# Two-block forward pass on one core: one load for the pool weights, an earlier expert chunk, and the combination's small operations on other engines

**Profiler page.** How to read it: one execution, slowest core, us unless ns; L and a number is a source line. 1 busy time by engine, 2 the same in 40 slices (tenths; PEclk the granted TensorE clock), 3 DMA queues, 4 the chain that set the end, 5 groups by cost and what they waited for, 6 DMA issues and landing times. The chain is left out here.

```text
span 2136.4 us, 42337 instructions
## 1 busy us (share of the span) xinstructions
PE 1976.3 (93%) x17799; PEld 1047.0 (49%) x17799; DVE 938.8 (44%) x1811; ACT 378.6 (18%) x628; POOL 295.3 (14%) x387
## 2 busy tenths in 40 slices
PE   6999978998899999999899986899989999999998
PEld 4545543443243443434343433345676568884443
DVE  3933453332232332323232325375564465546564
ACT  3410331111011111111111104233133210000000
POOL 1000002222122222222222221001220000000000
PEclk9999979999899999999999998999997999999999
DMA  9523868999999999999999998400101402224441
GB/s 367 206 81 134 301 236 359 414 412 424 425 424 424 424 424 424 425 425 422 424 424 422 420 421 309 143 0 1 46 21 41 168 18 100 79 79 167 158 183 53
DMA packets 123716, 557.00 MB, mean 261 GB/s; under 512 B 16114, under 2 KB 19286, under 8 KB 74322
## 3 DMA queue, kind: packets, MB, share of 16 engines
q1 hardware_dynamic: 114032, 536.21, 62.4%
q0 software_dynamic: 8256, 16.83, 2.1%
q10 hardware_dynamic: 1282, 1.75, 0.2%
HBM read 542.53 MB, written 16.92 MB: 262 GB/s over the span
## 5 line engine op out<-in xcount | busy, mean ns | idle before, releaser
L1440 PE MATMUL ps<-W,x_modulated 128*32 128x512 f32 x2640 | 323.8, 614 | 35.8 <-DMA W<-in_w_gu 25.0
L1572 DVE TENSOR_SCALAR gate<-ps 128x256 f32<-128x256 f32 x77 | 32.7, 424 | 534.9 <-PE ps L1444 534.9
L1440 PEld LDWEIGHTS ps<-W,x_modulated 128*32 128x32 f32 x2640 | 91.4, 111 | 221.7 <-issue 159.5
L1440 PE MATMUL ps<-W_high,x_modulated 128*32 128x512 f32 x1376 | 173.1, 611 | 15.3 <-DMA W_high<-in_w_gu 12.7
L1532 ACT ACTIVATE sig<-gate 128x256 f32<-128x256 f32 x81 | 33.8, 417 | 828.1 <-DVE gate L1572 789.7
L1456 PE MATMUL ps<-W,hidden_turned 128*32 128x256 f32 x2736 | 163.8, 383 | 0.0
L1998 PE MATMUL ps<-turned_rows,W 128*128 128x512 f32 x336 | 148.3, 600 | 6.7 <-PEq L132 6.4
L1456 PEld LDWEIGHTS ps<-W,hidden_turned 128*32 128x32 f32 x2736 | 101.8, 111 | 61.2 <-issue 18.6
L3047 PE MATMUL ps<-turned_rows,W 128*128 128x256 f32 x512 | 116.4, 380 | 2.3 <-PE ps L3047 2.2
L1370 POOL DMA_INDIRECT x_rows<-moe_xn,rows_idx x81 | 108.1, 1334 | 69.1 <-POOL rows_idx L1376 66.5
L3204 PE MATMUL ps<-W,mix_room 128*128 128x512 f32 x256 | 115.2, 593 | 1.7 <-PEq L2353 1.5
(11 more groups left out here) (606 smaller groups left out, 2765.6 us busy)
## 6 DMA issues: line engine op xcount, KB each, us to landing
W<-in_w_gu SPq DMA_DIRECT2D x139, 1024.0 KB
W<-in_w_down SPq DMA_DIRECT2D x71, 1024.0 KB
W_high<-in_w_gu SPq DMA_DIRECT2D x69, 1024.0 KB
W_high<-in_w_down SPq DMA_DIRECT2D x35, 1024.0 KB
W<-in_mlp_w SPq DMA_DIRECT2D x32, 1024.0 KB, 6.2
W<-in_w_ada SPq DMA_DIRECT2D x12, 2048.0 KB, 9.1
turned_rows<-in_w_gu SPq DMA_DIRECT2D x24, 1024.0 KB
h<-in_w_gu SPq DMA_DIRECT2D x24, 1024.0 KB
```

Of the source, the lines that this page charges most:

```text
L1440: last = pe.matmul(gu_out(j), xs[:, kk, :], quarter(ex.view(n), j), start=kk == 0, stop=False)
L1572: dve.tensor_scalar(gate[:], gu_bank[:, 0:256], SWIGLU_LIMIT, None, ALU.min).then_inc(gated, 1)
```

**Timings so far.**

- time, median of 3 runs: 2140.54 us (2138.15 to 2142.18)
- profiled execution: 2138.15 us, span 2136.4 us
- mean granted TensorE clock: 0.961
- TensorE matmul busy: 1976.3 us, 93%
- VectorE, ScalarE, GpSimd busy: 938.8, 378.6, 295.3 us
- DMA over the span: 262 GB/s; in slices 9 to 23 of 40 it moves 412 to 425 GB/s

**Reference program.**

```python
# first block, mixer: p = modulate(rmsnorm(x, norm_mix_w), ...) @ w_in;  pool_in = the last 512 columns of p
# first block, experts: per token the sum over its top 4 of 32 experts
gu = xblk @ w_gu[e] + b_gu[e]
gate, up = jnp.split(gu, 2, axis=-1)
gate = jnp.minimum(gate, SWIGLU_LIMIT)
up = jnp.clip(up, -SWIGLU_LIMIT, SWIGLU_LIMIT)
act = (up + 1.0) * gate * jax.nn.sigmoid(SWIGLU_ALPHA * gate)
return act @ w_down[e] + b_down[e]
...
def rmsnorm(x, w):
    var = jnp.mean(xf * xf, axis=-1, keepdims=True)
    return (xf * lax.rsqrt(var + EPS) * w.astype(jnp.float32)).astype(x.dtype)
...
# x = rmsnorm(x + experts' sum, final_norm_w) leaves the first block, and the second begins with
h = rms_norm(x, norm_mix_pre[l])
proj = (h @ w_in[l]).astype(f32)
```

**Change tried.** Four edits. The pool weights come in one DMA with one semaphore, and TensorE waits for it before `project(0)`. Chunk 18 is loaded at the end of the first phase, as soon as the last store of `moe_xn` has landed, and chunks 19 to 21 no longer wait for the first gathered rows. In the combination the mean values move from GpSimd to VectorE, and the copy of tile 2 (`keep`) from ScalarE to GpSimd. TensorE's sums over the planes run half by half (bank outside, plane inside), so that they wait for both planes first.

```diff
--- before.py
+++ after.py
@@ -239,9 +239,9 @@
         dlof, dhif = (sb(n, [P, TT * TOPK]) for n in ("dest_lo_f", "dest_hi_f"))
         tabf, one_row = sb("tabf", [P, E_ + 3]), sb("one_row", [P, E_])
 
-        c_in, vec_in, vec_in_2, gk_in, const_in, r_in, v_in, inv_in, bg_in = (sem(n) for n in (
-            "c_in", "vec_in", "vec_in_2", "w_gk_in", "const_in", "w_r_in", "w_v_in", "pool_inv_in", "b_gate_in"))
-        slot_in, pool_in = [sem(f"slot_in_{s}") for s in range(4)], [sem(f"w_pool_in_{p}") for p in range(4)]
+        c_in, vec_in, vec_in_2, gk_in, const_in, r_in, pool_in, v_in, inv_in, bg_in = (sem(n) for n in (
+            "c_in", "vec_in", "vec_in_2", "w_gk_in", "const_in", "w_r_in", "w_pool_in", "w_v_in", "pool_inv_in", "b_gate_in"))
+        slot_in = [sem(f"slot_in_{s}") for s in range(4)]
         x_in = [sem(f"x_in_{i}") for i in range(NT)]
         res_in = sem("residual_in")
         c_turn, c_cols, sig_done, narrow_done, v_turn, v_cols, v_zero, gk_zero = (sem(n) for n in ("c_turn", "c_cols", "sig_done", "narrow_done", "v_turn", "v_cols", "v_zero", "w_gk_zero"))
@@ -302,8 +302,7 @@
             for t in range(4):
                 load(t, w_ada(t))
             sp.dma_start(w_r, w_cols(a["w_in"], *W_IN["r"])).then_inc(r_in, 16)
-            for p in range(4):
-                sp.dma_start(w_pool_in[:, 2 * p:2 * p + 2, :], w_cols(a["w_in"], *W_IN["pool"])[:, 2 * p:2 * p + 2, :]).then_inc(pool_in[p], 16)
+            sp.dma_start(w_pool_in, w_cols(a["w_in"], *W_IN["pool"])).then_inc(pool_in, 16)
             for q in range(4):
                 sp.dma_start(inv[q], a["const_pool_inv"][0, q:q + 1, :].to_broadcast([P, T])).then_inc(inv_in, 16)
             sp.dma_start(wp, a["w_pool"][0].rearrange("g c d -> c g d")).then_inc(inv_in, 16)
@@ -376,6 +375,7 @@
             sp.wait_ge(xm[0], 32)
             sp.wait_ge(xm[1], 16)
             sp.wait_ge(xn_last, 16)
+            ex.load(sp, 18)
             sp.wait_ge(h_out, 16 * (TT - 1))
             sp.wait_ge(h_last, 16)
 
@@ -585,8 +585,6 @@
                 for kk in range(lo, hi):
                     if j == 0:
                         pe.wait_ge(modx, 2 * kk + 2)
-                        if kk % 2 == 0:
-                            pe.wait_ge(pool_in[kk // 2], 16)
                     last = pe.matmul(ps[j % 2][:, 0:n], lhs(kk), rhs(kk), start=kk == 0, stop=kk == KD - 1)
                 if hi == KD:
                     last.then_inc(pj, 1)
@@ -739,6 +737,7 @@
             ada(3)
             spread(3)
 
+            pe.wait_ge(pool_in, 16)
             project(0)
             pe.wait_ge(r_in, 16)
             for kk in range(KD):
@@ -1343,8 +1342,7 @@
         @block.sync
         def _(sp):
             first_in = w.first["in2"]
-            sp.wait_ge(x_first, 16)
-            for n in range(18, MOE_SLOTS):
+            for n in range(19, MOE_SLOTS):
                 ex.load(sp, n)
             sp.dma_start(k.gate_rows[:, 0, :], a["final_norm_w"].rearrange("(o d) -> o d", o=1).to_broadcast([P, D])).then_inc(gain_in, 16)
             for e in range(E_):
@@ -1687,7 +1685,8 @@
 
     def vector(self, dve):
         k, m, hT = self.k, self.m, self.hT
-        ps, root, VR = k.ps, self.root, VEC["norm_mix_pre_2"]
+        ps, ms, root, eps_v, VR = k.ps, self.ms, self.root, self.eps_v, VEC["norm_mix_pre_2"]
+        link = linker(dve, self.vch)
 
         def add(i, q):
             dve.wait_ge(self.got[i][q], 16)
@@ -1704,6 +1703,12 @@
                 dve.wait_ge(self.summed, 2 * i + s + 1)
                 dve.tensor_tensor(half, ps[2 * i + s][:], half, ALU.add).then_inc(self.added, 1)
 
+        def mean(i):
+            dve.wait_ge(self.sq, 2 * i + 2)
+            link(dve.tensor_scalar(root[:, i, 0:1], ms[:, i, 0:1], 1.0 / D, EPS, ALU.mult, ALU.add))
+            link(dve.tensor_scalar(eps_v[:, i:i + 1], root[:, i, 0:1], EPS, None, ALU.mult))
+            dve.tensor_scalar(root[:, i, 1:2], ms[:, i, 1:2], 1.0 / D, eps_v[:, i:i + 1], ALU.mult, ALU.add).then_inc(self.means, 1)
+
         def scales(i):
             dve.wait_ge(self.sd, i + 1)
             dve.reciprocal(root[:, i, :], root[:, i, :]).then_inc(self.rec, 1)
@@ -1720,10 +1725,13 @@
         for i in range(TT):
             for q in range(BY_PE, TOPK):
                 add(i, q)
+            if i:
+                mean(i - 1)
             add_sums(i)
             if i:
                 scales(i - 1)
             gain(i)
+        mean(TT - 1)
         scales(TT - 1)
         pre = k.vec[:, VR + 4:VR + 8].rearrange("p (q o) -> p q o", o=1).to_broadcast([P, 4, P])
         for i in range(TT - 2, TT):
@@ -1732,20 +1740,12 @@
         dve.wait_ge(self.ev_v, 2)
 
     def gpsimd(self, pool):
-        ms, root, eps_v = self.ms, self.root, self.eps_v
-        link = linker(pool, self.vch)
-        for i in range(TT):
-            pool.wait_ge(self.sq, 2 * i + 2)
-            link(pool.tensor_scalar(root[:, i, 0:1], ms[:, i, 0:1], 1.0 / D, EPS, ALU.mult, ALU.add))
-            link(pool.tensor_scalar(eps_v[:, i:i + 1], root[:, i, 0:1], EPS, None, ALU.mult))
-            pool.tensor_scalar(root[:, i, 1:2], ms[:, i, 1:2], 1.0 / D, eps_v[:, i:i + 1], ALU.mult, ALU.add).then_inc(self.means, 1)
-            if i < TT - 1:
-                continue
+        for i in range(TT - 2, TT):
             pool.wait_ge(self.rec, i + 1)
             pool.wait_ge(self.sq, 2 * i + 2)
             out, gained, scale = self.keep(i)
             pool.tensor_scalar(out, gained, scale, None, ALU.mult).then_inc(self.kept_p, 1)
-        pool.wait_ge(self.kept_p, 1)
+        pool.wait_ge(self.kept_p, 2)
 
     def tensor(self, pe):
         ps, tile = self.k.ps, lambda i: slice(i * P, (i + 1) * P)
@@ -1754,10 +1754,10 @@
             pe.wait_ge(self.routes, BY_PE * (i + 1))
             for q in range(BY_PE):
                 pe.wait_ge(self.got[i][q], 16)
-                for s in range(2):
+            for s in range(2):
+                for q in range(BY_PE):
                     last = pe.matmul(ps[2 * i + s][:], self.route[i % 3][:, q, :], self.rows[i][:, q, 512 * s:512 * s + 512], start=q == 0, stop=q == BY_PE - 1)
-                    if q == BY_PE - 1:
-                        last.then_inc(self.summed, 1)
+                last.then_inc(self.summed, 1)
 
         def turn(i):
             pe.wait_ge(self.diags, i + 1)
@@ -1821,9 +1821,8 @@
         squares(TT - 1)
         roots(TT - 1)
         turned(TT - 2, 0)
-        keep(TT - 2)
         turned(TT - 1, 0)
-        act.wait_ge(self.kept, TT - 1)
+        act.wait_ge(self.kept, TT - 2)
         act.wait_ge(self.ev_a, 2 * TT - 2)
```

**After the run.** Run time went up by 0.6%.

The changed kernel took 2153.24 us (median of 4 runs, 2149.20 to 2154.18) against 2139.35 us for the kernel before, timed beside it: 13.9 us more, a ratio of 1.006 with a 95% interval of 1.0042 to 1.0079. The forecast was 2142.5 us with a range of 2137 to 2148.5. The profiled execution has a span of 2150.7 us against 2136.4 us, 14.3 us more.

What follows compares the result with a forecast made beforehand. Bounds: TensorE at the start, the weight stream through most of the expert stage, VectorE in the combination. Terms 2.3 - 1.5 + 1.2 = +2 us, from 2140.5 to about 2142.5 us, range 2137 to 2148.5.

Steps and rivals of the forecast that it cites:

- the pool wait: Start, before project(0): TensorE must have all 2 MB, landing at about 40.9 us, so it starts 2.3 us later.
- the earlier chunks: Experts' entry: chunk 18 earlier and 19 to 21 without the wait fill a DMA hole; net -1.5 us.
- 4 us of gain: Experts' entry: filling the hole in DMA traffic should take away about 4 us of waits and low clock.
- a later gather: Experts' entry: the first gather shares the engines with 3 to 4 MB; its 3.0 us landing may become 5 to 6.
- its worst case: Gather held behind all chunks and late project(0) dropping the clock, +3 us each more, giving 2148.5 us.
- the shift is carried in full: First phase: TensorE and VectorE stay busy through most of it, so +2.3 us is carried to its end.
- The combination: Combination: VectorE lengthened 1.8 us by three small operations per tile; last eviction, less savings, moves by about +1.2 us.
- the wrong engine: Combination's end: followed VectorE's last eviction at 1336.81, moved about +1.2 us; GpSimd's two copies end about with it.
- The other side: Experts' entry: if the gather keeps its 3 us, the sum is about 2139 us.

**Why the prediction was wrong.**

The kernel became 13.9 us slower (2153.24 against 2139.35 us), where +2 us was forecast. The main cause is the wait for the whole of the pool weights before the first projection: with that edit alone the kernel took 7.1 us more (ratio 1.0027, interval 1.0016 to 1.0039), and with the pool weights put back into the changed kernel the loss shrank from 13.9 to 5.8 us. The second cause is the gather of the first rows, which now shares the DMA engines with weight chunks.

Two steps of the prediction failed. It put the pool wait at +2.3 us, and the trace shows +6.2. It put the earlier chunks at -1.5 us, 4 us of gain less a later gather, and the gain did not come: with both chunk edits alone the kernel took 3.3 us more by the medians.

**The pool wait: the mechanism was right, its size was not.** The prediction had TensorE start the first projection 2.3 us later, by 2 MB and the small gate weights (0.13 MB) behind a chunk landed at 35.2 us, at 380 GB/s. The trace of the changed kernel has it start 4.4 us later, at 42.99 instead of 38.55 us. The chunk ahead landed at 35.84 us in this execution, 0.65 us later than before, and the wait behind it was 7.2 us where 5.7 were reckoned. The DMA view of the changed kernel from 35.8 to 43 us shows what the sum left out:

```profile
DMA packets 1548, 2.62 MB, mean 364 GB/s; under 512 B 96, under 2 KB 374, under 8 KB 1547
...
q1 hardware_dynamic: 1116, 2.15, 82.7%
q10 hardware_dynamic: 431, 0.46, 22.1%
```

SyncE's queue (q1) moved 2.15 MB, about the 2.2 reckoned, but at 299 GB/s and not 380: some 380 GB/s was the rate of all queues together. ScalarE's queue (q10) moved 0.46 MB in the same time, which at the 389 GB/s of this stretch in the kernel before is an estimated 1.2 of the 1.5 us. The Trainium skill says, in "DMA: Bandwidth & Descriptors", section "Issuing engines are not separate DMA queues", that DMAs started by different engines run on the same 16 DMA engines and interleave; the two queues of this trace agree. The sum is not closed by this: in the three other kernels with the wait SyncE's queue moved 2.34 to 2.64 MB in the 7.2 to 8.1 us before the projection, more than the two loads hold.

**The clock behind the wait was priced only as an unlikely case.** After 3.85 us without work TensorE's clock stood at 0.50 from 44 to 46 us, and the first projection took 8.83 instead of 7.04 us, +1.8 us. The prediction named a drop of the clock only in its worst case, at +3 us. The Trainium skill, "TensorE: Matmul & The Clock Gate", section "HAM oscillation — how this bites in real kernels", describes a wait for DMA after which the next products start at the low clock; this trace agrees. Together the first projection ended 6.2 us late, and the first phase ended exactly so: its last product, the slot table, moved from 314.00 to 320.22 us. That the shift is carried in full was right. A kernel with four DMAs that are all waited for lost 6.6 us, against 7.1 with the one DMA, a difference inside the noise, so it is the wait and not the size of the DMA.

**The earlier chunks: the sign was wrong.** The prediction put -1.5 us on the experts' entry: 4 us gained by filling a hole in the traffic, less 2 to 3 us for a later gather. The price was somewhat larger than reckoned: the gather of the first rows landed 6.5 us after its issue instead of 3.0, and TensorE, which waits for nothing else there, started 3.5 us later on top of the late first phase. The gain did not come at all. From TensorE's first product of the experts to the first issue of the result loads, which bring the experts' outputs to the combination, it was 978.5 to 979.2 us in the four profiled kernels with both chunk edits, and 977.9 to 979.1 us in the five with neither. After the gather the chunks are paced by the places that TensorE has read: SyncE's queue waited 10.9 us for a product before it could load the next chunk, and the DMA engines ran at 208 GB/s from 337 to 340 us. TensorE's stall and low clock of 355 to 360 us stood again at 365 to 370 us. With both chunk edits alone the ratio was 1.0012 (interval 0.9997 to 1.0027) and the gather landed after 6.3 us. With only chunk 18 early it landed after 5.2 us, but the stage from the gather's issue to the result loads grew by 1.3 us, against 3.6 with both. Part of the delay even comes with the pool wait alone (first use 4.7 us after the issue instead of 3.0), which makes this stage 1.2 us longer there.

**The combination: the number was about right, partly by luck.** Forecast was +1.2 us, from the means alone: 0.6 us for each of three tiles, less what the last mean and a copy taken off ScalarE save. The trace shows 0.36 us per tile, and with the means and the copy moved but the sums in their old order the second block started only 0.2 us later, counted from VectorE's first add of the stage. The order of TensorE's sums, which start only when both planes are there, had no term in the forecast and cost 0.5 to 1.1 us. Together that is 0.7 to 1.3 us in three traces; the 1.7 us by which the stage of the changed kernel grew (41.1 to 42.7 us) hold another 0.4 from a later landing of the result loads. The prediction also followed the wrong engine to the end of the stage: VectorE's last eviction ends 3.4 us later after the result loads' issue than before, but the second block starts 5.7 to 5.8 us after the end of GpSimd's last copy in all ten profiled kernels, and this copy moved by 1.7 us. In the times nothing can be told from zero: 2140.54 against 2139.87 us (ratio 1.0001, interval 0.999 to 1.0011).

**The bounds.** The prediction's worst case, a gather held behind all the chunks and a low clock behind the late projection at +3 us each, gave 2148.5 us. That is still 4.7 us below the measured time, and it kept the 4 us of gain. The other side, the gather keeping its 3 us, is 2140.0 us by the prediction's own terms (2140.5 + 2.3 - 4 + 1.2) and not 2139.

**What adds up and what stays open.** Pool wait 7.1 us and chunks 3.3 us make 10.4 us, and the two together measured 10.5 us (ratio 1.0047, interval 1.003 to 1.0064). The combination alone cost 0.7 us by the medians, so the parts make 11.1 us of the 13.9 that the whole change measured. In the changed kernel's profiled execution, 14.3 us longer than before, the first phase holds 6.2 us, the gather 3.5, the experts after it 0.7, the combination 1.7 and the rest 2.3, each rounded. The missing 2.8 us may be chance: the interval of the whole, 1.0042 to 1.0079, overlaps that of the two parts together. The ten profiled kernels, one execution each, split by stretches:

| stretch, us | where its edit is absent | where it is there |
|---|---|---|
| start to the slot table product (pool wait) | 312.2 to 315.4 | 319.9 to 322.7 |
| issue of the gather to the experts' first product (both chunk edits) | 4.4 to 6.2; with chunk 18 alone 6.8 | 7.8 to 8.3 |
| from there to the first issue of the result loads (both chunk edits) | 977.9 to 979.1; with chunk 18 alone 977.5 | 978.5 to 979.2 |
| VectorE's first add to the second block's first product (all of the combination's edits) | 34.2; with the old order of the sums 34.4 | 34.9 to 35.5 |
| the second block to the end (untouched) | 790.9 to 796.2 | |

In the changed kernel the rest of the program from the second block on was 2.3 us longer than before (795.5 against 793.2 us), with the clock at 0.50 and not 0.62 in its first five microseconds. This is inside the spread of the last row, where no edit reaches, so it is no sign that the edits disturb each other.

**What to carry to other kernels.**

Loading in pieces with their own semaphores is worth most where the consumer is ready before the load has landed: its start is then set by the first piece. Merging the waits moves it to the last byte, here by 4.4 us, with 1.8 us for the drop of TensorE's clock on top. When reckoning a landing, add the bytes of every queue that is active, not only of the one in question. Bytes loaded early only help if the stream they belong to is what is waited for next; before filling a hole in the DMA traffic, look for the small transfer that was using the quiet. And before pricing the last operation of a stage, find the engine that the next stage really waits for.

**What the runs showed of the hardware.**

A small gather is slowed by the large transfers that are already under way, not only by what is issued beside it. It took 3.0 us to its landing where the DMA share around it was 0.30, 3.6 us at 0.51 and 4.7 us at 0.70, where only the first phase's chunks were late. It took 5.2 us where 1 MB more was issued 7 us ahead of it (share 0.92), and 6.3 to 6.8 us where three more chunks were issued from 0.8 us ahead of it on.

TensorE's clock can differ at the same place in kernels that differ only elsewhere. Behind the same 2.75 us without work and one product of 0.33 us stands this row, in the timelines of the kernel before and of the one with only the two chunk edits, whose first phase is the same up to there:

```profile
119.28 3.61 PE L590 MATMUL ps<-W,W_high 128*128 128x512 f32 x8
```

```profile
118.92 5.30 PE L591 MATMUL ps<-W,W_high 128*128 128x512 f32 x8
```

In the second the clock was granted at 0.60 from 119 to 121 us and at 0.70 from 121 to 124 us, in the first at 1.00 throughout. Of the six profiled kernels with this first phase, two show the drop and four do not. The drop costs 1.7 us behind one such wait, and the runs of the kernel before alone spread from 2132.8 to 2147.7 us: a difference of 2 us between two profiles need not come from the edit that sets them apart.
